# Second input projection: ten of its tiles as five pairs of seven half-size products, pool inputs first, two gates through DRAM

### Which function is being tuned?

```python
h = _rms(x, norm_g[l]) * (1.0 + scale[:, None, :]) + shift[:, None, :]
hc = _rms(ctx, norm_g[l]) * (1.0 + scale_c) + shift_c
u = h @ w_in[l]                 # columns: cq 256, ckv 128, k_rope 64, gate_a 512, pool_in 512, gate_p 512
uc = hc @ w_in[l]               # only ckv and k_rope of it are used
q, k, v = _mla_qkv(u, ...)      # from cq, ckv, k_rope
attn = _attend(q, k_all, v_all)
br_a = silu(gate_a) * attn
br_p = silu(gate_p) * _multiscale_pool(pool_in, w_pool, pool_scale)
# _multiscale_pool: per group of 128 features the mean over a window of 2, 4, 8 or 16 tokens,
# minus pool_in, times w_pool of the group (128x128), times pool_scale
y = concat([br_a, br_p]) @ w_out[l]
x_new = x + gate[:, None, :] * y
```

### Which lines change?

The first two slabs after the keys are now two of the pool inputs; the other two follow. The pooled products, which used to stand behind each gate, come between them and write to banks 6 and 7 of their own. The ten tiles left (`cq`, `gate_a`, `gate_p`) are five pairs: per pair, seven products of 12 matmuls on blocks of 512 by 512, four of which take combinations of activation blocks (`HX`) and four sums of weight blocks. The results of the pool branch and the silu of `gate_a` are stored in DRAM and read back. In the last line of each loop over `HX`, k=4 is done during pair 0.

TensorE:

```diff
-        gemm(J + 4, L + 2, XBh, XBl, KD, w8)
-        gemm(J + 5, L + 3, XBh, XBl, KD, w8)
-
         def lora_sums(n):
 
-            if n == 2:
+            if n == 3:
                 pe.wait_ge(sem("y_ready"), 8)
                 row_sums(sqck, NKEY, sem("lora_sq"), 3)
...
-        j, L = Lin(JOBS["ga"]), Lin(SLABS["ga"])
-        gemm(j, L, XBh, XBl, KD, w8)
-        gemm(j + 1, L + 1, XBh, XBl, KD, w8, between=lora_sums)
-        gemm(j + 2, L + 2, XBh, XBl, KD, w8)
-        gemm(j + 3, L + 3, XBh, XBl, KD, w8, between=lora_scales)
-        J, L = Lin(JOBS["pin"]), Lin(SLABS["pin"])
-        for gq in range(4):
-            gemm(J + gq, L + gq, XBh, XBl, KD, w8, begins=3 if gq == 2 else 1)
-        J, L = Lin(JOBS["pool"]), Lin(SLABS["pool"])
-        for n, gq in enumerate(GROUPS):
-            gemm(J + 2 * n, L + n, XBh, XBl, KD, w8)
+        def pooled_product(n):
+
+            gq = GROUPS[n]
+            pe.wait_ge(split_done, SLABS["w_pool"] + 2)
             pe.wait_ge(sem("branch2_lo"), n + 1)
...
+        gemm(J, L, XBh, XBl, KD, w8, between=lora_sums)
+        gemm(J + 1, L + 1, XBh, XBl, KD, w8, begins=3)
+        pooled_product(0)
+        gemm(J + 2, LB, XBh, XBl, KD, w8)
+        pooled_product(1)
+        gemm(J + 3, LB + 1, XBh, XBl, KD, w8)
...
+        def u_product(p, k):
+
+            g, o = UP_AT[p, k], win_bank(p, k)
+            slot, cols = u_ring(g)
+            pe.wait_ge(*on("u_split", g + 1))
+            if p == 0 and k in HX:
+                pe.wait_ge(*on("hx_dve", 4 + HX_ORDER.index(k) + 1))
...
+            for j in range(4):
...
+                for i, (wp, bp) in enumerate(((whi, bh), (whi, bl), (wlo, bh))):
+                    last = mm(o, wp[:, slot, w], bp, start=k in (1, 2, 5) and j == 0 and i == 0,
+                              stop=j == 3 and i == 2, skip_group_check=True)
+            last.then_inc(sem("u_done"), 1)
+
+        for p, k in UP_AT:
+            u_product(p, k)
+            if (p, k) == (0, 1):
+                pooled_product(2)
+            if (p, k) == (0, 5):
+                pooled_product(3)
```

ScalarE:

```diff
             act.wait_ge(sem("h_n"), m + 1)
             fn(XBh[:, m, :], hT[:, m, :], ACT.Identity, bias=mod_sb[:, m, 0:1]).then_inc(sem("h_hi"), 1)
-        row_log(Q1, D, 6, 0, S, at_col=6 * H)
-        row_scale(PS[:, 6 * H:6 * H + S], Q1[:, :]).then_inc(sem("rbc_ready"), 1)
+            fn(hfull[:, m, :], hT[:, m, :], ACT.Identity, bias=mod_sb[:, m, 0:1]).then_inc(sem("h_hi"), 1)
+        row_log(rbc, D, 6, 0, S, at_col=6 * H)
+        row_scale(PS[:, 6 * H:6 * H + S], rbc[:, :]).then_inc(sem("rbc_ready"), 1)
+
+        def comb_hi(k):
+
+            b, k0, c0 = HX[k]
+            act.wait_ge(*on("hx_dve", HX_ORDER.index(k) + 1))
+            fn(xch[:, b, :, :], hfull[:, k0:k0 + 4, c0:c0 + H], ACT.Copy).then_inc(sem("hx_hi"), 1)
+
+        for k in HX_ORDER[:3]:
+            comb_hi(k)
         keys_out(J + 2, 0, S)
         rope_out(J + 3, 0, S)
...
+        act.wait_ge(sem("y_out"), GOES_ON["y_out"][1] + 8 * 16)
+        row_log(sqck, 128, 7, 0, NKEY)
+        row_scale(PS[:, ST:ST + NKEY], sqck[:, :]).then_inc(sem("rbc_ready"), 1)
+        act.wait_ge(sem("ck_f"), 1)
+        fn(CKh[:, :], ckvT[:, :], ACT.Copy).then_inc(sem("ck_hi"), 1)
+        pool_in(0)
```

VectorE:

```diff
             if m >= 1:
-                dve.wait_ge(sem("h_hi"), m)
+                dve.wait_ge(sem("h_hi"), 2 * m)
...
+        dve.wait_ge(sem("h_hi"), 16)
+        for n, (to, a, b) in enumerate((((0, 0), (0, H), (0, 0)), ((0, H), (4, H), (0, H)), ((4, H), (4, H), (0, 0)), ((4, 0), (4, 0), (4, H)))):
+            o, x, y = (hfull[:, k0:k0 + 4, c0:c0 + H] for k0, c0 in (to, a, b))
+            if n:
+                dve.wait_ge(*on("hx_dve", n))
+            tt(o, x, y, ALU.subtract).then_inc(sem("hx_dve"), 1)
         dve.wait_ge(sem("rbc_ready"), 5)
         for m in range(8):
             stt(R[:, m, :], R[:, m, :], col("g_final", m), PS[:, 6 * H:6 * H + S], ALU.mult, ALU.mult).then_inc(sem("y_ready"), 1)
 
+        def comb_low(k):
+
+            b, k0, c0 = HX[k]
+            dve.wait_ge(*on("hx_hi", HX_ORDER.index(k) + 1))
+            tt(XAl[:, k0:k0 + 4, c0:c0 + H], hfull[:, k0:k0 + 4, c0:c0 + H], f32(xch[:, b, :, :]), ALU.subtract).then_inc(sem("hx_dve"), 1)
+
+        for k in HX_ORDER[:3]:
+            comb_low(k)
...
+        for x in (upad, wA, wB):
+            nc.vector.memset(x[:, :], 0.0).then_inc(sem("pads2_zero"), 1)
```

More of the change, by code:

```diff
@@ L56 @@
 for _name, _n in (("glu", 2), ("mix_b", KD // 2), ("mix_a", KD // 2), ("wo", KD),
-                  ("ffn", 4), ("down", 4 * (NDC - 1) + 2), ("ple", KD), ("mla_in", 4), ("ga", 4),
-                  ("pin", 4), ("w_pool", 2), ("pool", 4), ("heads", HEADS), ("out", 2), ("end", 0)):
+                  ("ffn", 4), ("down", 4 * (NDC - 1) + 2), ("ple", KD), ("mla_in", 2),
+                  ("pin", 2), ("w_pool", 2), ("pin_b", 2), ("heads", HEADS), ("out", 2), ("end", 0)):
     SLABS[_name] = _at
@@ L65 @@
                   ("ffn", 4), ("down0", 16), ("ctx", 2), ("p", 2), ("down", 8 * (NDC - 3)), ("ffn_end", 8),
-                  ("ple", 2 * KD + 2), ("mla_in", 6), ("ga", 4), ("pin", 4), ("pool", 8), ("heads", 0),
+                  ("ple", 2 * KD + 2), ("mla_in", 4), ("pin", 4), ("heads", 0),
                   ("out", 2), ("end", 0)):
@@ L139, with up_columns @@
                 "o_copy": ("xt_pe", 8), "o_add": ("xt_sb", 8), "o_out": ("short_tap", 8)})
+NUP = 5
+UP_AT = {(0, 1): 0}
+for _p in range(NUP):
+    for _k in (2, 6, 5, 7):
+        UP_AT[_p, _k] = len(UP_AT)
+    if _p + 1 < NUP:
+        UP_AT[_p + 1, 1] = len(UP_AT)
+    for _k in (4, 3):
+        UP_AT[_p, _k] = len(UP_AT)
+UP_PRODUCTS = len(UP_AT)
+UP_OF = {g: pk for pk, g in UP_AT.items()}
+GATE_P = {3: (0, 1), 4: (2, 3)}
+def up_columns(p):
+    if p in GATE_P:
+        return OFF_GP + GATE_P[p][0] * P, OFF_GP + GATE_P[p][1] * P
+    first = OFF_GA + 2 * (p - 1) * P if p else 0
+    return first, first + P
+GOES_ON.update({"u_raw0": ("st_raw0", 640), "u_raw1": ("st_raw1", 640), "u_sum": ("st_sum", 4 * PAIRS), "u_hi": ("st_hi", 7 * PAIRS),
+                "u_split": ("st_split", 7 * PAIRS), "u_done": ("st_done", 4 + 7 * PAIRS), "u_copy": ("st_copied", 1 + PAIRS),
+                "u_add": ("st_read", 10 + 10 * PAIRS), "u_act": ("gelu", NF), "u_dve": ("fc_tap", 3 * NF), "hx_dve": ("tc_dve", 12),
+                "hx_hi": ("tc_act", 20), "wp_done": ("b12_read", 1), "wp_read": ("gq_ready", 1), "wp_out": ("modw_in1", 192),
+                "wp_in0": ("modw_in2", 192), "wp_in1": ("modw_in3", 192), "ga_out": ("modw_in0", 192), "ga_in": ("f_out", 16 * NF)})
 class Lin:
@@ L265, in build_program @@
     sqkr = at("sq_kr", [ROPE, NKEY], F32, o_t + 10240)
[L266 to L272, removed]
+    U3 = at("u3", [P, NKEY], F32, o_t + 5120)
+    upad = at("u_pad", [P, TB // 4], F32, o_r + 11264)
+    wA = at("win_a", [P, TB // 4], F32, o_r + 11264 + TB)
+    wB = at("win_b", [P, TB // 4], F32, o_r + 11264 + 2 * TB)
+    inv = rbc
+    pl = at("pooled", [P, S], F32, o_t + 26112)
+    assert o_t + 26112 + KB4 <= nc.sbuf_usable_end
     QNh = at("qn_hi", [P, S], F32R, o_xbh)
@@ L487, in out_bank, with u_ring, u_raw, u_sum @@
         return PS[:, H * b:H * (b + 1)]
+    def u_ring(g):
+        e = (0, 2, 1, 3)[3 if g == UP_PRODUCTS - 2 else g % 4]
+        return e % 2, slice(H * (e // 2), H * (e // 2 + 1))
+    def u_raw(p, r):
+        return raw[:, r // 2, H * (r % 2):H * (r % 2 + 1)] if p % 2 == 0 else wraw[:, r, H:S]
+    def u_sum(p, r):
+        return wsum[:, r, H:S] if p else (upc[1], upd[1])[r // 2][:, H * (r % 2):H * (r % 2 + 1)]
+    def u_source(p, k):
+        return u_raw(p, {1: 0, 2: 1, 4: 3}[k]) if k in (1, 2, 4) else u_sum(p, {5: 0, 6: 1, 7: 2, 3: 3}[k])
+    def u_raw_in(engine, p):
+        engine.wait_ge(*on(f"u_raw{p % 2}", 64 * (p // 2 + 1)))
+    HX = {5: (3, 0, 0), 7: (0, 0, H), 6: (2, 4, H), 4: (1, 4, 0)}
+    HX_ORDER = (5, 7, 6, 4)
     def value_bank(i):
@@ L755, in sync_program, with u_load, ga_store, pool_results @@
                  A["w_pool_2"][0, 2 * u:2 * u + 2].rearrange("g p n -> p g n"))
-        for n, gq in enumerate(GROUPS):
-            slab8(Lin(SLABS["pool"] + n), w2, OFF_GP + gq * P)
+        for i in range(2):
+            slab8(Lin(SLABS["pin_b"] + i), w2, OFF_PIN + GROUPS[2 + i] * P)
+        def u_load(p):
+            first, second = up_columns(p)
+            for r in range(4):
+                c = (first, second)[r // 2]
+                sp.dma_start(u_raw(p, r).rearrange("p (k n) -> p k n", n=P),
+                             w2[H * (r % 2):H * (r % 2 + 1), c:c + P].rearrange("(k p) n -> p k n", p=P)
+                             ).then_inc(sem(f"u_raw{p % 2}"), 16)
+        def ga_store(p):
+            sp.wait_ge(*on("u_act", 3 * p + 2))
+            sp.dma_start(gdram[2 * p - 1], upd[p % 2][:, :]).then_inc(sem("ga_out"), 16)
+            sp.wait_ge(*on("u_act", 3 * p + 3))
```

(231 more changed lines are left out.)

180 lines of the change are left out of this document (84 added, 96 removed).

### What did one profiled run look like?

The page is one execution under the profiler, slowest core; times in us unless marked ns, Lnnn a source line. Parts: engine busy times, 40 slices in busy tenths (PEclk is TensorE's granted clock), DMA queues, the critical chain, the costliest instruction groups (busy, mean ns, idle before and its releaser), DMA issues.

```text
span 1904.2 us, 23795 instructions
## 1 busy us (share of the span) xinstructions
PE 1864.6 (98%) x8807; PEld 1544.8 (81%) x8807; DVE 1397.6 (73%) x1423; ACT 733.7 (39%) x990; POOL 906.7 (48%) x632
## 2 busy tenths in 40 slices
PE   7999999999999999999999999999999999999998
PEld 6788888778888888888887788878788878888887
DVE  7989988667348889898989786574633846667683
ACT  5433344441225333333341200243433236766643
POOL 5866766533334555555566555332233521222462
PEclk9999999999999999999999999999999999999999
DMA  4112234356112323232336435111123210000052
GB/s 164 52 45 89 67 111 144 122 177 187 45 45 66 100 67 99 66 99 66 99 136 232 146 106 198 56 41 38 45 82 112 84 45 1 12 12 1 1 177 67
DMA packets 190952, 166.63 MB, mean 88 GB/s; under 512 B 11267, under 2 KB 168912, under 8 KB 190864
## 3 DMA queue, kind: packets, MB, share of 16 engines
q1 hardware_dynamic: 189536, 162.82, 27.0%
q10 hardware_dynamic: 1328, 2.60, 0.4%
HBM read 134.72 MB, written 30.41 MB: 87 GB/s over the span
## 4 chain that ended last, share of the span: by engine, by line
PE 84%; DVE 8%; ACT 3%; issue 2%; DMA 1%; POOL 1%; ACTq 0%; SPq 0%; DVEq 0%
PE ps L963 33%; PE ps L1251 19%; PE ps L1108 16%; PE ps L1638 3%; PE ps L1454 2%; PE ps L1489 1%; PE ps L1487 1%; PE ps L1488 1%; PE ps L1468 1%; PE ps L1465 1%; PE ps L1471 1%; PE ps L1474 1%; PE ps L1462 1%; DVE resid L2707 1%; DVE mod_acc L2410 1%
## 5 line engine op out<-in xcount | busy, mean ns | idle before, releaser
L833 POOL TENSOR_TENSOR small<-ones 128x1 f32<-128x1 f32 x75 | 22.2, 296 | 479.0 <-PE ps L963 438.7
L963 PE MATMUL ps<-xb_hi,whi 128*128 128x512 f32 x752 | 244.6, 393 | 5.1 <-DVE resid L2707 2.3
L963 PE MATMUL ps<-xb_lo,whi 128*128 128x512 f32 x752 | 242.2, 389 | 0.0
L963 PE MATMUL ps<-xb_hi,wlo 128*128 128x512 f32 x752 | 242.0, 389 | 0.0
L838 POOL TENSOR_TENSOR wlo<-raw,whi 128x1024 fp32r<-128x1024 f32 (+1 forms) x72 | 197.4, 2742 | 6.0
L879 POOL TENSOR_TENSOR wlo<-w_sums,whi 128x512 fp32r<-128x512 f32 x80 | 138.1, 1745 | 82.3 <-ACT whi L1956 82.3
L963 PEld LDWEIGHTS ps<-xb_hi,whi 128*128 128x128 f32 x752 | 140.2, 188 | 38.0 <-DVE resid L2707 3.1
L963 PEld LDWEIGHTS ps<-xb_lo,whi 128*128 128x128 f32 x752 | 141.2, 188 | 29.7 <-issue 0.2
L963 PEld LDWEIGHTS ps<-xb_hi,wlo 128*128 128x128 f32 x752 | 141.2, 188 | 29.6
L2390 DVE SCALAR_TENSOR_TENSOR ps<-glu_pad,tab,ps 128x1024 f32<-128x1024 f32 x116 | 149.2, 1286 | 2.9
L933 POOL TENSOR_SCALAR prob<-prob,small 128x512 f32<-128x512 f32 x64 | 50.5, 802 | 180.8 <-DVE small L3045 180.2
(11 more groups left out here) (493 smaller groups left out, 4824.6 us busy)
## 6 DMA issues: line engine op xcount, KB each, us to landing
t<-in_w_mod SPq DMA_DIRECT2D x48, 256.0 KB, 2.9
f_scratch<-t SPq DMA_DIRECT2D x22, 512.0 KB, 2.7
raw<-in_w_down SPq DMA_DIRECT2D x22, 512.0 KB, 4.2
raw<-in_w_up SPq DMA_DIRECT2D x40, 256.0 KB, 3.7
w_raw<-in_w_up SPq DMA_DIRECT2D x40, 256.0 KB, 3.7
raw<-in_w_in SPq DMA_DIRECT2D x18, 512.0 KB, 4.0
raw<-in_w_in SPq DMA_DIRECT2D x36, 256.0 KB, 4.0
w_in_raw<-in_w_in SPq DMA_DIRECT2D x32, 256.0 KB, 3.7
```

The costliest lines, as they stand in the source:

```text
L833: nc.gpsimd.tensor_tensor(small[:, 106 + slab.slot:107 + slab.slot], ones[:, 0:1], ones[:, 0:1], ALU.mult)
L963: ins = mm(dst[j], w, r[j], start=first and f, stop=last and l)
```

### How long did it take before?

| | before |
|---|---|
| time, median of 3 runs | 1904.95 us (1904.12 to 1905.85) |
| span of the profiled execution | 1904.2 us |
| PE busy | 1864.6 us (98%), 8807 matmuls |
| PEld busy | 1544.8 us (81%) |
| DVE busy | 1397.6 us (73%) |
| ACT busy | 733.7 us (39%) |
| POOL busy | 906.7 us (48%) |
| PE's share of the chain that ended last | 84% |
| PE clock granted | 9 tenths or more in all 40 slices |
| DMA | 166.63 MB, mean 88 GB/s |

### What was expected?

TensorE was taken to bound the kernel. The terms, -13.6 + 11 + 13 + 3 + 1, gave about +14 us, cut to +11 us: 1916 us, 8 times in 10 between 1903 and 1925.

### What happened to the run time?

The edit cost 1.4% of the run time.

| | before | after |
|---|---|---|
| median time | 1905.4 us (1904.12 to 1906.65) | 1931.93 us (1931.22 to 1933.78) |
| ratio | | 1.014, 95% interval 1.0125 to 1.0154 |
| span of the profiled execution | 1904.2 us | 1929.9 us |
| PE busy, matmuls | 1864.6 us, 8807 | 1862.0 us, 8747 |
| DVE busy | 1397.6 us | 1436.7 us |

The change costs 26.5 us. The 60 matmuls are gone, yet TensorE's busy time fell by 2.6 us only. VectorE has 39 us more to do and ScalarE 45 us.

The account below looks back on a forecast made before the run.

Parts of the forecast that it names:

- 60 matmuls fewer, 0.227 us each: On TensorE, ten tiles of 48 matmuls become 35 products of 12, 480 falling to 420: 13.6 us less.
- entry: bank pair emptied late, eighth residual tile late, second copy of h: First pool input's gemm waits for ScalarE's copies and a residual tile: about 10 us lost, some 1 us for the copy.
- wait before pooled product 0: Behind the second pool input, TensorE waits for VectorE's chain to the pooled tile: a stall of 13 us.
- fourth block combination: On ScalarE and VectorE behind product 7 of pair 0: costs some 3 us more.
- hand-over to the heads: Passing from the pairs to the heads: costs 1 us.
- discount for upper estimates: Taken off the whole sum because each wait is an upper estimate: about +14 us became +11 us.
- So it begins at about 1441: a stall of 13 us: Start of pooled product 0, with the second pool input done at about 1427 us and VectorE's chain still running.
- Each wait is an upper estimate: The reason given for taking some off the sum of about +14 us, leaving +11 us.
- In the later pairs GpSimd, VectorE and ScalarE keep up: After pair 0, the helper engines were to keep up; no term was added to the sum.
- The way to the other side: VectorE and ScalarE pass the entry early, both stalls under 3 us each: about 1898 us; chance of faster 0.14.

### Why was the prediction wrong, and where it was right?

The forecast was slower, by 11 us (1916 us, 1903 to 1925); measured were 26.5 us. The direction and the mechanism held, the size did not.

The main cause: the change puts the block combinations of h (18.9 us of VectorE before the pool branch, 5.6 us of ScalarE before the bank pair is emptied, and a second copy of h) and the pool branch's own chain ahead of TensorE, with two gemms of 10.9 us as the only cover. TensorE then waits 5.0, 4.0, 13.3 and 3.7 us, and runs at its lower clock behind each wait. With the combinations left out the kernel took 1912.3 us instead of 1931.9; with the pooled products one gemm later it took 1925.2 us; with both edits 1908.1 us, 0.14% over the kernel before, where the waits left were the short ones. (Without the combinations four of each seven products take plain blocks of h, so these kernels show the schedule, not a usable result.) In the trace of that last kernel, its fastest execution, the stage from the first gemm behind the keys to the heads took 161.6 us against 163.8 before and 180.1 with the whole change. The 161.6 us are what 60 matmuls fewer would give (150.2) plus 9.8 us of waits and 1.6 us of clock, so nothing there points to a further cost of the pairs; the timed result, 2.7 us over the kernel before, does not show a saving.

The terms of the sum, forecast and measured in the two traces:

| term | forecast | measured |
|---|---|---|
| 60 matmuls fewer, 0.227 us each | -13.6 | -13.6 |
| entry: bank pair emptied late, eighth residual tile late, second copy of h | +11 | +9.8 (5.0, 4.0, and 1.6 against 0.8 us at the h tiles) |
| wait before pooled product 0 | +13 | +13.3 |
| fourth block combination | +3 | +3.7 |
| waits in the later pairs | 0 | +2.1 |
| TensorE at the lower clock behind the waits | 0 | +7.7, of which 3.8 count (below) |
| hand-over to the heads | +1 | +3.5 |
| discount for upper estimates | -3 | 0 |

The measured column adds up to 26.5 us, the difference of the medians. Between the two traces it is 25.7 us: the first gemm behind the keys begins 4.9 us later and not 5.8, the kernel before had a wait of 0.9 us in this stage too, and 1.0 us arises behind the first score product.

**The sum held the waits and nothing for the clock behind them: that term was missing.** Behind the wait of 13.3 us the first six matmuls of 512 columns took 2.69 us (1443.96 to 1446.65), the same six without a wait before them 1.40 us (1457.70 to 1459.10). Behind the 3.7 us wait, the first product that takes the fourth combination (12 matmuls) took 5.2 us and not 2.7 (0.427 us a matmul against 0.227). The first gemm lost 1.8 us, and the row sums with what follows 2.1. Together 1.8 + 2.1 + 1.3 + 2.5 = 7.7 us. In the profile the granted clock reads 0.50 in the two stretches of 5 us from 1434 to 1444, where TensorE did nothing: the lower of its two levels, 1.2 GHz. That it is a cost by itself was shown by filling the four waits with dummy matmuls, which gave back 5.1 us (1926.8 us) while the first three waits ended within 1.1 us of when they had. The Trainium skill, "TensorE: Matmul & The Clock Gate", section "What's actually happening", says that the array's clock is 1.2 GHz when idle and 2.4 GHz when busy; the traces agree (granted clock 0.50 in the idle stretches, 1.00 in the busy ones).

Only half of the 7.7 us lengthens the kernel. The 1.8 and 2.1 us lie ahead of the wait for pooled product 0, and that wait ends with VectorE's low part (1443.86 us): at full clock TensorE would have been there earlier and waited longer. The dummies bear this out: they gave back 0.25 us up to pooled product 0 and 3.7 us behind it. So the missing term made the forecast 1.3 + 2.5 = 3.8 us too low by itself; the other half is inside the next step.

**"So it begins at about 1441: a stall of 13 us": the length was right by luck, the start 3 us early.** The forecast had TensorE done at 1427 us and VectorE at 1441 (14 us by its own figures); measured were 1430.7 and 1444.0. TensorE came later for the clock behind the first two waits (3.9 us). VectorE came later because the four block differences took 12.2 us and not 9.6, and one window addition 3.27 us and not 1.24. Counted at the start of pooled product 0, the miss is this: 3 us there, 3.8 us of clock behind it, 3 us of discount, 2.5 us in the hand-over, 2.1 us in the later pairs and 0.7 us at the fourth combination, together 15.1 us.

**"Each wait is an upper estimate": wrong.** They were close, or low (13.3 for 13, 3.7 for 3; only the entry came out 1.2 us under, and the end of its wait, forecast for 1408 us (1407.2 by its own terms), came at 1408.8). A sum of named waits was cut by 3 us for no row.

**"The hand-over to the heads 1 us": it costs 3.5 us.** From the first key product of head 0 to the first score product it was 17.6 us before, and 21.0 to 21.3 us in every kernel with the pairs. The keys' low part begins 5.3 us behind the first key product (1584.11 - 1578.85) where it began 2.9 us behind (1560.57 - 1557.63), and what it waits for last is ScalarE's high part:

```profile
1579.84 1.06 ACT L2350 ACTIVATE u_first<-u_first 128x1024 f32<-128x1024 f32 x1 [2.40 <-DVE u_first L3291]
1580.81 2.56 ACT L2401 ACTIVATE kr_hi_hi<-k_rot 64x1280 fp32r<-64x1280 f32 x2
...
1584.11 1.80 DVE L3373 SCALAR_TENSOR_TENSOR kn_lo<-ps,tab,kn_hi 128x512 fp32r<-128x512 f32 x3 [0.23 <-ACT kn_hi L2425]
```

The silu of the last gate, which ScalarE used to take straight from the bank, now waits for VectorE's last add, so ScalarE's copies for the keys begin 2.0 us behind the first key product where they began 0.4 us ahead of it. VectorE would not have been ready much sooner: it has two gating products behind that add where it had one, 1.64 and 2.59 us long, and they end at 1583.87 us. Then it has two low parts of the last pair between the queries where it had one, 1.2 us more. No experiment was made on this; it is read from the two traces.

**"In the later pairs GpSimd, VectorE and ScalarE keep up": nearly.** TensorE waits 1.3 and 0.8 us there, for ScalarE's copies in the last pair. Apart from these and the clock the products run at 0.227 us a matmul, as forecast. The stage of the pairs is not where the time went.

**The way to the other side** (both stalls, at the entry and before pooled product 0, under 3 us each, 1898 us) was ruled out by the order of VectorE's work alone: even without the combinations TensorE waited 12.4 us for pooled product 0.

Open: how much the trips of the gates and of the pooled results through DRAM cost. No wait of TensorE at this stage ends on such a transfer in the trace, and in the kernel with both edits, which keeps them all, waits on other engines and the clock leave no more than about 1 us of the stage for them; but none was taken out. Nor was a kernel measured that has the pairs with the pool inputs behind them, so what the combinations cost in the old order stays open.

### What carries over to other kernels?

A product saved on the limiting engine is paid with sums and copies on the others; their price is small in the steady stretch (2.1 us of waits here) and nearly all of it at the first use, where no work of the old kind is left to cover them. So put up the chain of each helper engine from the point where its inputs exist to the first product that needs it, and count what the limiting engine has to do meanwhile. And price a wait of TensorE as its length plus what the traces show behind such waits: here 1.3 to 2.5 us, and no less behind the short ones (1.7 us behind waits of 2.3 and 2.5 us in the kernel with the pooled products one gemm later), though in the kernel with both edits two of 2.1 and 2.2 us at the heads cost nothing more. Count it only where no later wait, ended by another engine's chain, swallows it.

### What did the runs show of the hardware that was not expected?

One VectorE addition with two inputs took 3.27 us where its neighbours of the same form took 1.24 us; it began at 1431.91 us, while GpSimd's split of a slab ran from 1430.63 to 1434.09 us:

```profile
1430.63 3.46 POOL L929 TENSOR_TENSOR wlo<-raw,whi 128x1024 fp32r<-128x1024 f32 x1
1431.91 3.27 DVE L3259 TENSOR_TENSOR win_a<-u_pad 128x1039 f32<-128x1039 f32 x1
1435.21 1.24 DVE L3259 TENSOR_TENSOR win_b<-win_a 128x1037 f32<-128x1037 f32 x1
```

It goes both ways: the split in the middle of VectorE's block differences took 4.27 us, another of the same form 2.38 us, and the longest of the four differences 4.33 us where the shortest took 2.28. The Trainium skill, "SBUF — State Buffer", section "SBUF: two separate sides", says that a VectorE operation with two SBUF inputs and a GpSimd operation that reads SBUF hold a shared port pair in turn, each for its whole length. These rows agree with it (the addition ends 1.1 us behind the split, about its own length); no run here took one of the two away. For the forecast it means that new two-input work on VectorE is dearer than its solo time wherever GpSimd splits weights: 12.2 us for the four differences instead of the 9.6 forecast.
